# Expert token rows fetched by an indirect DMA in place of gather products, with slots picked an item ahead and one turn moved

## What was changed

The token rows (256 x 1024) are written to DRAM once. Two small products of `sel` with pairs of gate and token number (`find`) give each slot its token; VectorE copies the numbers out of PSUM (`spots`), GpSimd fetches the 128 rows of the next item with an indirect DMA, and TensorE transposes them in eight pieces ahead of block 9. The first item is still gathered by products, in float32. `sel` is picked two items ahead. `selt` is compared on VectorE from the token numbers (`place`) and no longer transposed on TensorE. The scatter's third quarter waits for `spots`, because both use pb[2]. The fourth turn stands between the two passes of block 10. On VectorE the splits 11, 12 and 13 stand at blocks 9, 10 and 11, where splits up to 12 stood at blocks up to 9 before; ScalarE's split 12 is cut in two.

```diff
-        hth = sb("hth", [P, TT, D], F32R, over="g")
-        htl = sb("htl", [P, TT, D], F32R, over="g", skip=4 * TT * D)
+        rows_out = sb("rows_out", [P, TT, D], F32, over="g")
+        rows_in = sb("rows_in", [P, D], F32, over="g", skip=4 * TT * D)
+        tokens_at = sb("tokens_at", [P, 1], mybir.dt.int32)
+        toks = nc.dram_tensor("toks", (T, D), F32, kind="Internal").ap()
...
-        sel = sb("sel", [P, TT, P], F32R, over="up", skip=24 * P)
+        sel = sb("sel", [P, TT, P], F32, over="up", skip=24 * P)
...
-        slot_no = con[:, C_IOTA:C_IOTA + P]
-
-        slot_of = small[:, 128:128 + 2 * 12].rearrange("p (i t) -> p i t", t=TT)
-        gate_of = small[:, 152:152 + 2 * 12].rearrange("p (i t) -> p i t", t=TT)
+        slot_no, token_no = con[:, C_IOTA:C_IOTA + P], con[:, C_IOTA:C_PAIR]
+
+        slot_of = small[:, 128:128 + 2 * 13].rearrange("p (i t) -> p i t", t=TT)
+        pair_of = con[:, C_PAIR:C_COS].rearrange("p (i t k) -> p i t k", t=TT, k=2)
+        gate_of = pair_of[:, :, :, 0]
         slot_gate = small[:, 176:177]
+        slot_token, next_pair = small[:, 177:178], small[:, 178:180]
...
+
+            def fetch(i):
+                pool.wait_ge(next_done, i + 1)
+                pool.wait_ge(gath_done, i)
+                pool.sem_inc(fetch_due, 1)
+                nc.gpsimd.indirect_dma_start(rows_in[:, :], None, toks[:, :],
+                                             bass.IndirectOffsetOnAxis(tokens_at[:, 0:1], 0)).then_inc(row_in, 16)
+
+            for b in range(4):
+                t, at = b % 2, slice((b // 2) * 512, (b // 2) * 512 + 512)
+                pool.wait_ge(row_done, b + 1)
+                nc.gpsimd.dma_start(toks[t * P:(t + 1) * P, at], rows_out[:, t, at]).then_inc(row_out, 16)
+            pool.wait_ge(row_out, 4 * 16)
+            n = n_items(pool)
+            with pool.Fori(0, n, 1) as i:
+                fetch(i + 1)
 
...
-            def split_block(i, j):
+            def split_block(i, j, part=None):
 
                 act.wait_ge(blanded[j % BRAW], i * (16 * NB // BRAW) + 16 * (j // BRAW + 1))
                 act.wait_ge(unit_done, i * NB + (UNITS + j - BSPLIT + 1))
                 w = cols(j % NB)
-                nc.scalar.copy(bhi[:, j % BSPLIT, 0:w], braw[:, j % BRAW, 0:w]).then_inc(hi_done, 1)
+                at = slice(0, w) if part is None else slice(part * (w // 2), (part + 1) * (w // 2))
+                ins = nc.scalar.copy(bhi[:, j % BSPLIT, at], braw[:, j % BRAW, at])
+                if part != 0:
+                    ins.then_inc(hi_done, 1)
 
...
                 for b in range(4):
                     act.wait_ge(tok_tr, b // 2 + 1)
-                    nc.scalar.copy(hth[:, b % 2, (b // 2) * 512:(b // 2) * 512 + 512], TOK[b][:, :]).then_inc(tokh_done, 1)
+                    nc.scalar.copy(rows_out[:, b % 2, (b // 2) * 512:(b // 2) * 512 + 512],
+                                   TOK[b][:, :]).then_inc(row_done, 1)
 
             def rows(i):
 
                 act.wait_ge(gath_done, i + 1)
-                nc.scalar.copy(slot_gate, pb[2][:, 0:1])
+                act.wait_ge(unit_done, i * NB + (UNITS - 2))
                 for b in range(2):
                     nc.scalar.copy(xgh[:, 4 * b:4 * b + 4, :], pb[b][:, :]).then_inc(xgh_done, 1)
 
...
-                        if j == NB - 1:
+                        if j == 9:
+                            rows(i + 1)
+                            split_block(i, 12, part=0)
+                        elif j == 10:
+                            split_block(i, 12, part=1)
+                            split_block(i, 13)
+                        elif j == 11:
                             outputs(i + 1)
                         else:
                             split_block(i, j + BSPLIT)
-                        if j == 10:
-                            rows(i + 1)
-                        if j == 1:
-                            act.wait_ge(str_done, i + 1)
-                            nc.scalar.copy(selt[:, :], pb[3][:, 0:T]).then_inc(st_done, 1)
 
...
-            def tokens():
-                for b in range(4):
-                    dve.wait_ge(tokh_done, b + 1)
-                    at = slice((b // 2) * 512, (b // 2) * 512 + 512)
-                    nc.vector.tensor_tensor(htl[:, b % 2, at], TOK[b][:, :], hth[:, b % 2, at].bitcast(F32),
-                                            ALU.subtract).then_inc(tokl_done, 1)
-
...
                 assert step[0] == CHOSE_AT
-                tokens()
                 dve.wait_ge(ex_done, 1)
...
                 pick(0)
+                spots(0)
+                take_pairs(0)
+                pick(1)
 
...
-            def rows(i):
-                for b in range(2):
+            def spots(i):
+
+                dve.wait_ge(found, i + 1)
+                dve.wait_ge(pair_done, i)
+                nc.vector.tensor_copy(tokens_at[:, :], pb[2][:, 1:2])
+                nc.vector.tensor_copy(next_pair, pb[2][:, 0:2]).then_inc(next_done, 1)
+
+            def take_pairs(i):
+                dve.wait_ge(next_done, i + 1)
+                dve.wait_ge(f32_done, i * 4 + FF)
+                dve.wait_ge(st_done, i + 1)
+                nc.vector.tensor_copy(small[:, 176:178], next_pair).then_inc(pair_done, 1)
+
+            def place(i):
+
+                dve.wait_ge(pair_done, i + 1)
+                nc.vector.tensor_scalar(selt[:, :], token_no, slot_token, None, ALU.is_equal).then_inc(st_done, 1)
+
+            def rows(i, *halves):
+                for b in halves:
                     dve.wait_ge(xgh_done, i * 2 + (b + 1))
                     nc.vector.tensor_tensor(xgl[:, 4 * b:4 * b + 4, :], pb[b][:, :].rearrange("p (c s) -> p c s", c=4),
                                             xgh[:, 4 * b:4 * b + 4, :].bitcast(F32), ALU.subtract).then_inc(xgl_done, 1)
...
+                rows(0, 0, 1)
...
                             dve.wait_ge(unit_done, i * NB + (UNITS + j + 1))
                             dve.wait_ge(fs_done, i * 4 + (FF + gr + 1))
+                            if gr == 0:
+                                dve.wait_ge(pair_done, i + 1)
                             nc.vector.scalar_tensor_tensor(out=inner[:, 0:w], in0=act3[:, 0:w], scalar=slot_gate,
                                                            in1=H3[:, 0:w], op0=ALU.mult, op1=ALU.mult).then_inc(f32_done, 1)
                         if j == 1:
                             accumulate(i, x_acc)
+                            place(i)
+                        if j == 9:
+                            split_block(i, 11)
+                            take_pairs(i + 1)
+                        if j == 10:
+                            rows(i + 1, 0)
                         if j in TURN_AFTER:
                             gr = TURN_AFTER.index(j)
                             w = GROUPS[gr]
@@ -1114,16 +1163,18 @@
                             nc.vector.tensor_tensor(itl[:, gr % 2, 0:w, :],
                                                     pb[3][:, 0:w * P].rearrange("p (c s) -> p c s", c=w),
                                                     ith[:, gr % 2, 0:w, :].bitcast(F32), ALU.subtract).then_inc(fl_done, 1)
-                        if j == 9:
-                            dve.wait_ge(str_done, i + 1)
-                            pick(i + 1)
                         if j == 10:
-                            rows(i + 1)
-                        if j == NB - 1:
+                            rows(i + 1, 1)
+                            split_block(i, 12)
+                        elif j == 11:
                             outputs(i + 1)
-                            split_block(i, NB + BSPLIT - 2)
-                        elif j < NB - 2:
+                            split_block(i, 13)
+                        elif j < 8:
                             split_block(i, j + BSPLIT)
+                        if j == 2:
+                            pick(i + 2)
+                        if j == 0:
+                            spots(i + 1)
                 accumulate(n, x_last)
 
             start()
@@ -1423,23 +1474,30 @@
                 mm(at[2], ones, chose[:, 8:16], start=False, stop=True).then_inc(pos_done, 1)
                 keep_warm(WARM_SLOTS, pa[0])
 
+            def find(i):
+
+                pe.wait_ge(chosen, i * 2 + 2)
+                for t in range(TT):
+                    pair = pair_of[:, i, t, :] if isinstance(i, int) else \
+                        pair_of[:, bass.ds(i, 1), t, :].rearrange("p i k -> p (i k)")
+                    ins = mm(pb[2][:, 0:2], sel[:, t, :], pair, start=t == 0, stop=t == TT - 1)
+                ins.then_inc(found, 1)
+
             def gather(i):
 
+                pe.wait_ge(row_in, i * 16)
+                pe.wait_ge(x_acc, i * 4)
                 for c in range(KC):
-                    dst = pb[c // 4][:, (c % 4) * P:(c % 4 + 1) * P]
-                    for t in range(TT):
```

(61 more changed lines are left out.)

## What the kernel has to compute

```python
def swiglu(h, w1, w3, w2):
    return (jax.nn.silu(h @ w1) * (h @ w3)) @ w2

def moe(h, router, w1, w3, w2):          # N_EXPERTS 8, TOP_K 2, EXPERT_D_FF 1408
    logits = (h @ router).astype(jnp.float32)
    top_val, top_idx = lax.top_k(logits, TOP_K)
    top_w = jax.nn.softmax(top_val, axis=-1)
    gate = jnp.sum(jax.nn.one_hot(top_idx, N_EXPERTS, dtype=jnp.float32) * top_w[..., None], axis=-2)
    out = jnp.zeros_like(h)
    for e in range(N_EXPERTS):
        out = out + gate[..., e:e + 1] * swiglu(h, w1[e], w3[e], w2[e])
    return out
```

## Where the time went without the edit

| what | value |
|---|---|
| median of 3 | 1373.26 us (1371.94 to 1373.52) |
| profiled execution | 1373.14 us, span 1371.3 us |
| TensorE busy in the span | 1349.7 us (98%) |
| VectorE, ScalarE busy | 1126.9 us (82%), 754.4 us (55%) |
| chain that ended last, by engine | PE 95%, DVE 2%, ACT 1% |
| DMA | 295.67 MB, mean 216 GB/s |
| first gather of token rows, on TensorE | from 919.1 us, its gate reads from 922.9 us |
| VectorE's first planning step behind the first pick | 918.19 us |

### One profiled run, no edit

How to read it: one execution, slowest core, us unless ns; L and a number is a source line. 1 busy time by engine, 2 the same in 40 slices (tenths; PEclk the granted TensorE clock), 3 DMA queues, 4 the chain that set the end, 5 groups by cost and what they waited for, 6 DMA issues and landing times.

```text
span 1371.3 us, 25320 instructions
## 1 busy us (share of the span) xinstructions
PE 1349.7 (98%) x9782; PEld 1305.4 (95%) x9782; DVE 1126.9 (82%) x1527; ACT 754.4 (55%) x837; POOL 3.4 (0%) x10
## 2 busy tenths in 40 slices
PE   8999999999999999999999999989999999999997
PEld 8998999999999999999899999989999999999996
DVE  5999988887676655699999798758888889789796
ACT  6634445564554444553444557436666666667664
POOL 0000000000000000000000000000000000000000
PEclk9999999999999999999999999989999999999998
DMA  6666544555565555466644455636888888888870
GB/s 256 200 188 188 163 140 148 173 167 190 154 200 185 184 181 184 142 197 189 199 140 148 144 185 169 211 160 249 345 316 316 334 323 327 320 337 329 336 278 31
DMA packets 57106, 295.67 MB, mean 216 GB/s; under 512 B 6336, under 2 KB 6464, under 8 KB 44608
## 3 DMA queue, kind: packets, MB, share of 16 engines
q1 hardware_dynamic: 57024, 294.51, 62.2%
HBM read 293.44 MB, written 1.05 MB: 215 GB/s over the span
## 4 chain that ended last, share of the span: by engine, by line
PE 95%; DVE 2%; ACT 1%; DMA 0%; issue 0%; SPq 0%; DVEq 0%; ACTq 0%
PE pa L1152 14%; PE pa L1156 14%; PE pa L1153 14%; PE pa L1475 9%; PE pa L1281 6%; PE pa L1457 6%; PE pa L1458 6%; PE pa L1461 6%; PE pb L1156 2%; PE pb L1152 2%; PE pb L1153 2%; PE pb L1431 1%; PE pb L1432 1%; PE pb L1304 1%; PE pb L1291 1%; PE pb L1503 1%
## 5 line engine op out<-in xcount | busy, mean ns | idle before, releaser
L390 ACT CAST whi<-raw 128x1024 fp32r<-128x1024 f32 x290 | 302.6, 1047 | 309.1 <-PE pa L1156 223.8
L669 DVE TENSOR_TENSOR wlo<-raw,whi 128x1024 fp32r<-128x1024 f32 x290 | 354.7, 1224 | 101.1 <-ACT whi L390 98.3
L973 DVE TENSOR_TENSOR blo<-braw,bhi 128x3072 fp32r<-128x3072 f32 (+1 forms) x98 | 301.3, 3093 | 38.4 <-ACT bhi L591 38.1
L591 ACT CAST bhi<-braw 128x3072 fp32r<-128x3072 f32 (+1 forms) x98 | 251.0, 2563 | 33.2 <-PE pa L1461 33.2
L681 DVE SCALAR_TENSOR_TENSOR cv<-up,con,cv 128x256 f32<-128x256 f32 x480 | 201.2, 482 | 0.0
L1152 PE MATMUL pa<-hnh,whi 128*128 128x256 f32 x768 | 189.9, 285 | 0.0
L1153 PE MATMUL pa<-hnl,whi 128*128 128x256 f32 x768 | 188.3, 283 | 0.0
L1457 PE MATMUL pa<-bhi,xgh 128*128 128x384 f32 (+1 forms) x512 | 163.6, 329 | 2.2 <-DVE xgl L1072 2.2
L1458 PE MATMUL pa<-bhi,xgl 128*128 128x384 f32 (+1 forms) x512 | 160.9, 324 | 0.0
L1153 PEld LDWEIGHTS pa<-hnl,whi 128*128 128x128 f32 x768 | 147.3, 192 | 0.0
L1152 PEld LDWEIGHTS pa<-hnh,whi 128*128 128x128 f32 x768 | 147.3, 192 | 0.0
(11 more groups left out here) (234 smaller groups left out, 2386.2 us busy)
## 6 DMA issues: line engine op xcount, KB each, us to landing
raw<-wts SPq DMA_DIRECT2D x290, 512.0 KB, 3.6
braw<-big SPq DMA_DIRECT2D x72, 1536.0 KB, 7.5
braw<-last_group SPq DMA_DIRECT2D x24, 1024.0 KB, 4.9
con<-consts SPq DMA_DIRECT2D x1, 1752.0 KB, 11.7
x<-xt SPq DMA_DIRECT2D x4, 256.0 KB, 5.8
out<-yout SPq DMA_DIRECT2D x4, 256.0 KB, 2.3
con<-consts SPq DMA_DIRECT2D x1, 137.5 KB, 2.2
```

Source lines behind the costliest of these rows:

```text
L390: nc.scalar.copy(whi[:, u % RING, :], raw[:, u % RING, :]).then_inc(hi_done, 1)
L591: nc.scalar.copy(bhi[:, j % BSPLIT, 0:w], braw[:, j % BRAW, 0:w]).then_inc(hi_done, 1)
L669: nc.vector.tensor_tensor(wlo[:, u % RING, :], raw[:, u % RING, :], whi[:, u % RING, :].bitcast(F32), ALU.subtract).then_inc(lo_done, 1)
L973: nc.vector.tensor_tensor(blo[:, j % BSPLIT, 0:w], braw[:, j % BRAW, 0:w], bhi[:, j % BSPLIT, 0:w].bitcast(F32), ALU.subtract).then_inc(lo ...
```

## Measured

Slower: a run takes 0.92% more time than it did.

| | before | after |
|---|---|---|
| median, runs | 1372.6 us, 4 | 1385.45 us, 4 (1383.62 to 1386.15) |
| ratio, 95% interval | 1 | 1.0092 (1.0078 to 1.0106) |
| profiled execution, span | 1373.14 us, 1371.3 us | 1383.62 us, 1381.8 us |
| TensorE, VectorE busy | 1349.7, 1126.9 us | 1336.2, 1129.1 us |
| TensorE in the chain that ended last | 95% | 86% |

The kernel became 0.9% slower, although TensorE is busy for 13.5 us less. The profiled execution is the shortest of the four, so its span shows 10.5 us of a loss of 12.85 us.

What follows compares the result with a forecast made beforehand. TensorE bounds the loop; eight items gain about 3.5 us, the last perhaps 1 more, and planning before the loop costs about 3: net 1.5 to 2 us gained, 1371.5 us. Range 1362 to 1377 us.

Steps and rivals of the forecast that it cites:

- TensorE bounds an item of 53.26 us: Loop over eight expert items: TensorE is busy for all 53.26 us of an item, VectorE for 45.72.
- fetching the rows takes 2.85 us off its work: Each item: eight transposes (0.9 us) replace the 3.53 us gather, two selection transposes (0.2 us) go; TensorE's work falls to 50.4 us.
- the scatter waits about 2.4 us for it: Scatter's third quarter, each item: TensorE arrives after 16.9 us, VectorE's copy of token numbers after 19.3 us, counted from block 9's end.
- an item takes 52.8 us: Each item in the loop: TensorE's 50.4 us of work plus the wait of about 2.4 us.
- eight items gain 3.5 us: Whole loop: eight items of 52.8 us together gain about 3.5 us.
- the planning steps ahead of the loop cost about 3 us: Before the loop: VectorE's planning steps stand behind the first gather; less a dropped token remainder, about 3 us lost.
- the last item, with no such wait behind it, gains perhaps 1 us more: Last item: its tail has no scatter wait for the copy behind it, so perhaps 1 us more is gained.
- the way to slower: In the items: row fetch and weight reads collide, or moved splits delay block 11; 0.8 us an item, 1378 us; slower: 0.21.
- with the copy in time, 20 us and more would be won: Scatter's third quarter: should the copy of token numbers come in time, all 20 us and more would be won.

## Review

### Why the prediction was wrong

The main cause of the slowdown is one new wait in each item, and what TensorE's clock does behind it. The third quarter of the scatter waits 2.5 us for VectorE's copy of the token numbers out of a PSUM bank that both use; behind six of the eight waits the engine then runs at the lower clock. The waits take 18.7 us and the low clock about 9 us, while replacing the gather takes 2.53 us an item off TensorE, 20.2 us in eight. With the copy moved ahead of one split the kernel took 1357.06 us, and with the lookup result put in another bank, in the changed kernel's order on VectorE, 1356.85 us, against 1385.45 us for the change and 1372.4 us for the kernel before in those runs. A second loss, 2.2 us at the end of the first block, comes from VectorE's planning steps ahead of the loop.

- Said: TensorE bounds an item of 53.26 us, and fetching the rows takes 2.85 us off its work. Right in kind, a little too large. Eight transposes took 0.88 us where the gather took 3.53, and with the wait gone an item took 50.73 us, 2.53 us less than before. The sum left out both the gate reads that go (0.39 us) and the pair lookup that comes (0.34 us), which nearly cancel; where the other 0.3 us lies is open.
- Said: the copy stands behind three splits, and the scatter waits about 2.4 us for it, so that most of the gain comes back. Right: eight waits, 18.7 us in all, seven of about 2.5 us and the first 1.30 us.
- Said: so an item takes 52.8 us, and eight items gain 3.5 us. This is the step that failed. Work and wait alone give 53.16 us, as the item without a fall of the clock and the kernel with 18 unused products in the wait both show. That is 0.1 us less than before, no gain of weight. The sum then counted an idle stretch of TensorE at its length only. Behind it the clock was granted at 0.57 for 4 us, and the first products of the next block started 0.32 us apart, not 0.17. Six items took 54.67 us: 1.5 us each, 9 us in all, where the profiled executions differ by 10.5 us. With 18 unused products in the wait the granted clock stayed at 1.00 and the kernel took 1376.77 us, 8.7 us less than the change.
- The Trainium skill, "TensorE: Matmul & The Clock Gate", in the section "Part 1: The HAM clock gate", says that the array's clock has two levels and goes by how busy the engine has been of late. The traces agree in part: an item without an idle stretch reads 1.00, before the change and with the wait gone, and behind six of the waits of 2.5 us comes the 1.2 GHz level, for about 3.7 us in the item looked at closely; but behind the wait of 2.47 us in item 2 the clock stayed at 1.00.
- Said: the planning steps ahead of the loop cost about 3 us. Right in kind: the first block ended 2.23 us later, and with the planning steps put back ahead of the first copy its products started 2.5 us earlier and the kernel took 1381.98 us, 3.5 us less than the change.
- Said: the last item, with no such wait behind it, gains perhaps 1 us more. No run shows that gain. From the end of block 9 in the last item to the end of the span it was 28.85 us before and 26.03 us after, but in that stretch the kernel before still did the eighth gather with its gate reads, 3.92 us, and the changed one has no transposes there. Against it stands a wait that the prediction did not have: the scatter behind the loop waits 1.8 us for the remainder of the outputs, where it waited 0.2 us.
- Said: the way to slower is that row fetch and weight reads collide, or that splits moved behind block 9 delay later blocks. Neither happened. With the wait gone and these splits as in the change, DMA moved 354 GB/s, TensorE was busy for 50.69 of 50.73 us, and no product waited for a split.
- Said: with the copy in time, 20 us and more would be won. It was 15.3 us against the 1372.4 us of before in those runs. Eight items give the 20.2 us; the loss ahead of the loop (2.2 us) and the longer wait of the last scatter (1.6 us) were still in it.

### What to carry to other kernels

When work is taken off the bounding engine, list every new wait that it gets and ask what stands ahead of the releaser on its own queue: a copy of 0.15 us behind 9.9 us of splits is a late copy. If the wait only guards a shared buffer, another place for the result removes it without touching the order. And count an idle stretch of TensorE at more than its length until the trace shows the full clock behind it.

### What was not expected of the hardware

A wait of 2.5 us was enough to bring TensorE's granted clock down, for about 3.7 us (from 1047.1 to 1050.8 in the item shown). But it did not do so each time: behind the wait of 2.47 us in item 2 the clock stayed at 1.00, behind that of 2.49 us in item 3, with the same work around it, it fell, and then in every item to the last. In the kernel with the planning steps put back, which comes to the end of that wait 2.25 us earlier (991.70, not 993.95), the wait of 2.47 us in item 2 was followed by the lower clock as well. So the length of the wait alone does not decide it. Whether it differs between executions of one kernel is open too: the other three of the change took 1.4 to 2.5 us longer than the profiled one, at a mean granted clock of 0.983 and not 0.984. What sets this apart was not tried.

The fetch itself kept GpSimd busy for 0.94 us in an item of the changed kernel, and for 3.22 us where the copy stands ahead of a split, so that the fetch begins while VectorE works on that split. It cost nothing there, since nothing waited for the rows; the cause was not tried.
